# First stage and delta projections in one block, the rotary turn on VectorE, convolution taps in two groups

**Profile.** The page is one execution under the profiler, slowest core; times in us unless marked ns, Lnnn a source line. Parts: engine busy times, 40 slices in busy tenths (PEclk is TensorE's granted clock), DMA queues, the critical chain, the costliest instruction groups (busy, mean ns, idle before and its releaser), DMA issues. The chain is left out here.

```text
span 2687.1 us, 55812 instructions
## 1 busy us (share of the span) xinstructions
PE 2490.5 (93%) x23143; PEld 1315.8 (49%) x23143; DVE 1245.7 (46%) x2253; ACT 576.6 (21%) x1130; POOL 567.0 (21%) x758
## 2 busy tenths in 40 slices
PE   5999968888999799889999999998899999999996
PEld 3444457776444477534444444444444443343342
DVE  4444456664882588456773321246323232222231
ACT  3333223222111477511111121033000000000000
POOL 0011145552210100121110111000233332322332
PEclk8999968999999899999999999999899999999998
DMA  7011010000100000211333331152669899868633
GB/s 251 24 31 31 17 43 12 19 20 27 62 16 0 16 1 1 54 34 29 89 87 86 94 118 39 60 203 86 235 244 395 330 376 397 306 241 310 213 88 82
DMA packets 198525, 320.35 MB, mean 119 GB/s; under 512 B 13600, under 2 KB 135943, under 8 KB 198119
## 3 DMA queue, kind: packets, MB, share of 16 engines
q1 hardware_dynamic: 183175, 294.11, 30.4%
q0 software_dynamic: 15168, 23.60, 4.0%
HBM read 299.63 MB, written 22.50 MB: 120 GB/s over the span
## 5 line engine op out<-in xcount | busy, mean ns | idle before, releaser
L1090 PE MATMUL p_w<-hT,w_c 128*128 128x512 f32 (+1 forms) x640 | 251.8, 552 | 0.0
L2905 DVE STREAM_TRANSPOSE rows_turned<-rows 128x256 f32<-128x256 f32 x74 | 33.0, 445 | 450.8 <-PE p_gate_up L3022 450.8
L3022 PE MATMUL p_gate_up<-region,rowsT 128*32 128x512 f32 x1688 | 189.6, 592 | 2.7 <-DMA region<-in_w_up 2.7
L3059 ACT ACTIVATE sigmoid<-p_gate_up 128x256 f32<-128x256 f32 x73 | 28.1, 385 | 740.3 <-PE p_gate_up L3022 740.3
L1090 PEld LDWEIGHTS p_w<-hT,w_c 128*128 128x128 f32 x640 | 120.2, 190 | 128.4 <-issue 117.5
L2379 DVE SCALAR_TENSOR_TENSOR region<-gated,taps,region 128x1024 f32<-128x1024 f32 x120 | 156.9, 1307 | 3.8
L3022 PE MATMUL p_gate_up<-hT,rowsT 128*32 128x512 f32 x1232 | 144.7, 608 | 9.4 <-DVEq L3064 3.9
L2991 POOL DMA_INDIRECT sum_rows<-y,rows_to_add x73 | 117.6, 1611 | 151.3 <-DVE y L3086 144.5
L2147 PE MATMUL p_part<-hT,w_gate 128*128 128x512 f32 x288 | 128.1, 594 | 0.0
L946 DVE TENSOR_REDUCE part_max<-p_scores 128x1 f32<-128x512 f32 (+3 forms) x128 | 105.2, 822 | 36.9 <-PE p_scores L810 32.2
L3022 PEld LDWEIGHTS p_gate_up<-region,rowsT 128*32 128x32 f32 x1688 | 59.6, 110 | 117.7 <-issue 111.1
(11 more groups left out here) (446 smaller groups left out, 4375.9 us busy)
## 6 DMA issues: line engine op xcount, KB each, us to landing
region<-in_w_down SPq DMA_DIRECT2D x48, 512.0 KB
region<-in_w_gate SPq DMA_DIRECT2D x42, 512.0 KB
region<-in_w_up SPq DMA_DIRECT2D x42, 512.0 KB
hT<-in_w_gate SPq DMA_DIRECT2D x35, 512.0 KB
hT<-in_w_up SPq DMA_DIRECT2D x35, 512.0 KB
w_b<-in_w_mod SPq DMA_DIRECT2D x32, 512.0 KB
hT<-in_w_down SPq DMA_DIRECT2D x30, 512.0 KB
w_unit<-in_w_gate SPq DMA_DIRECT2D x27, 512.0 KB
```

The source lines that it names most:

```text
L1090: last = nc.tensor.matmul(p_w[i % 5][:, 0:size], w[n][:, c, :], k.hT[:, c, at:at + size], start=(c == 0), stop=(c == KD - 1))
L2905: nc.vector.transpose(k.xm[:, :, :].rearrange("p c t -> p (c t)"), k.xg[:, :]).then_inc(s("x_taken"), 1)
L3022: last = nc.tensor.matmul(p_gu[part, :].rearrange("p (m c r) -> p m c r", m=2, r=BLK), xT[:, c, :], unit[:, :, j], start=(c == 0), stop=(c ...
L3059: nc.scalar.activation(sg[:, :], p_gu[:, 0:W], ACT.Sigmoid).then_inc(s("sigmoid"), 1)
```

**Starting point.**

| what | value |
| --- | --- |
| median of three runs | 2692.24 us (2688.21 to 2695.15) |
| profiled execution, its span | 2688.99 us, 2687.1 us |
| busy in the span | PE 2490.5, DVE 1245.7, ACT 576.6, POOL 567.0 us |
| DMA, 0 to 20, 20 to 40, 40 to 60 us | share 0.79, 1.04, 0.58; 292, 392, 160 GB/s |
| granted clock, the same stretches | 1.00, 0.94, 0.59 |
| `qkv`, 675 to 850 us | PE 175.00 busy, DVE 130.30, POOL 32.06 |
| `branches`, 1180 to 1240 us | PE 51.91 busy of 60, granted clock 0.94 |

**Computes.**

```python
sh1, sc1, ... = split(silu(c) @ w_mod + b_mod, 6)         # context: the same with c_ctx
p_lat = (rms_norm(x, norm1_w) * (1 + sc1) + sh1) @ w_in   # all branches' columns
p_ctx = (rms_norm(ctx, norm1_w) * (1 + csc1) + csh1) @ w_in[:, :CTX_COLS]
# attention: q, k normalized per head; latent q, k get the axial rotary turn
def rope_rotate(x, cos, sin):                             # halves of 16 within 32 channels
    x1, x2 = split(x, 2, axis=-1)
    return concatenate([x1 * cos - x2 * sin, x2 * cos + x1 * sin], axis=-1)
# conformer: depthwise convolution, 31 taps over 512 channels
y = a * sigmoid(g); y = depthwise_conv(y, conv_dw_w) + conv_dw_b
# gated delta rule: q, k, v, z and 16 thin columns (beta, decay) of w_in, then a chunked scan
```

**Change tried.**

`prepare` and `delta_in` become `front`, one block. Vectors load from ScalarE's queue, the other small ones behind two token tiles; latent tiles 2 to 5 come first, then the context's, then the rest. The modulation sums are turned one by one, and three parts of `hT` are modulated as their tiles come, by ScalarE (three channels) and VectorE (five), in one instruction each with scale and shift; the thin projections wait part by part. `qkv` has five banks `p_q`. VectorE turns by a 32x32 transpose, two products with exchanged halves, and a transpose back; the table of sines holds signs and is turned likewise. The twelve early taps become six and six.

```diff
@@ rope_table
-        out[p, 0], out[p, 1] = np.cos(ang), np.sin(ang)
+        out[p, 0], out[p, 1] = np.cos(ang), np.sin(ang) * (-1.0 if p % 32 < 16 else 1.0)
+    out[:, 1] = out[:, 1].reshape(4, 32, SEQ // 32, 32).transpose(0, 3, 2, 1).reshape(P, SEQ)
@@ qkv
+        def halves(t, i):
+            return t.rearrange("p (b u n) -> p b u n", u=2, n=16)[:, :, i, :]
-        p_q = [k.ps(st, f"p_q{i}", [P, 512]) for i in range(3)]
+        NB = 5
+        p_q = [k.ps(st, f"p_q{i}", [P, 512]) for i in range(NB)]
-        p_r = [k.ps(st, f"p_r{i}", [P, 512]) for i in range(2)]
...
-                        nc.tensor.matmul(p_r[r % 2][:, :], k.c("rot"), qn[r % 2][:, :], start=True, stop=True) \
-                            .then_inc(s("turned"), 1)
...
-                        after(dve, "turned", r)
+                        after(dve, "normed", m)
+                        ch.run(nc.vector.transpose(qT32[:, :], qn[r % 2][:, :]))
+                        nc.vector.tensor_tensor(halves(sined[:, :], 0), halves(qT32[:, :], 1),
+                                                halves(rope[:, 1, pos:pos + 512], 0), ALU.mult)
+                        ch.run(nc.vector.tensor_tensor(halves(sined[:, :], 1), halves(qT32[:, :], 0),
+                                                       halves(rope[:, 1, pos:pos + 512], 1), ALU.mult))
                         after(dve, "roped", r - 1)
-                        nc.vector.tensor_tensor(t2[:, :], p_r[r % 2][:, :], rope[:, 1, pos:pos + 512], ALU.mult) \
-                            .then_inc(s("sined"), 1)
-                        after(dve, "sined", r)
+                        ch.run(nc.vector.transpose(t2[:, :], sined[:, :]))
                         after(dve, "cosed", r)
@@ front
+    BY_ACT = 3
+    ORDER = [2, 3, 4, 5, 0, 1, 6, 7, 8, 9]
+    SUMS_AFTER = [1, 3, 5, 7]
+    MODULATED = [(LATENT[0], 0, 4), (slice(0, CTX), 1, 6), (LATENT[1], 0, 10)]
+    LOADS = ["x0", "x1", "w0", "x2", "x3", "w1", "x4", "x5", "w2", "x6", "x7", "w3", "x8", "x9"]
...
+                for j in range(10):                     # TensorE
+                    turn(j)
+                    if j == 1:
+                        turn_vectors()
+                        pe.wait_ge(f("silu_ready"), 1)
+                    elif j == 4:
+                        spread_rows()
+                    if j - 1 in SUMS_AFTER:
+                        turn_sums(SUMS_AFTER.index(j - 1))
+                    if j in SUMS_AFTER:
+                        sums(SUMS_AFTER.index(j))
...
+                            if 4 * c + j < BY_ACT:      # TensorE, thin projections
+                                modulated_by_act(pe, i, 4 * c + j)
+                            else:
+                                modulated_by_dve(pe, i, 4 * c + j)
...
+                for j in range(9):                      # VectorE
+                    norm(j)
+                    if j:
+                        store(j - 1)
+                    if j == 1:
+                        vectors_ready()
+                    elif j == 2:
+                        rows_ready()
...
+                mod_ready()
+                norm(9)
+                modulate(0)
+                store(8)
+                modulate(1)
+                store(9)
+                modulate(2)
@@ branches
-    TAPS_EARLY = [0, 12, 12, 12]
+    TAPS_EARLY = [(0, 0), (6, 6), (6, 6), (6, 6)]
...
-                    convolve(done, done + TAPS_EARLY[i])
-                    done += TAPS_EARLY[i]
+                    convolve(done, done + TAPS_EARLY[i][0])
+                    done += TAPS_EARLY[i][0]
                     dve.wait_ge(s("glu_copied"), 3 * i + 3)
...
                     V.tensor_tensor(y[:, i, PAD:PAD + H], c11, c21, ALU.mult).then_inc(s("gated"), 1)
+                    convolve(done, done + TAPS_EARLY[i][1])
+                    done += TAPS_EARLY[i][1]
```

More of the change, by code:

```diff
@@ L511, in qkv @@
         t1 = [k.sb(st, f"cosed{i}", [P, 512]) for i in range(2)]
-        t2 = k.sb(st, "sined", [P, 512])
+        qT32, sined = k.sb(st, "qn_turned", [P, 512]), k.sb(st, "sined", [P, 512])
+        t2 = k.sb(st, "sined_back", [P, 512])
+        def halves(t, i):
+            return t.rearrange("p (b u n) -> p b u n", u=2, n=16)[:, :, i, :]
         behind_v = HEADS * (SEQ + TOK) + TOK // P * BW
@@ L559, in project @@
                         pe.wait_ge(s("load_k" if which else "load_q"), 16 * (m // NP + 1))
-                    after(pe, "normed", m - 3)
+                    after(pe, "normed", m - NB)
                     for c in range(KD):
-                        last = nc.tensor.matmul(p_q[m % 3][:, 0:size], w[which][:, c, :], k.hT[:, c, at:at + size],
+                        last = nc.tensor.matmul(p_q[m % NB][:, 0:size], w[which][:, c, :], k.hT[:, c, at:at + size],
                                                 start=(c == 0), stop=(c == KD - 1))
@@ L571, in sum_squares @@
                         .then_inc(s("summed"), 1)
-                def turn(m):
-                    r = turn_of(m)
-                    if r is not None:
-                        after(pe, "normed", m)
-                        after(pe, "sined", r - 2)
-                        nc.tensor.matmul(p_r[r % 2][:, :], k.c("rot"), qn[r % 2][:, :], start=True, stop=True) \
-                            .then_inc(s("turned"), 1)
                 def sum_outputs(i):
@@ L589, in _ @@
                         sum_squares(m - 1)
-                    turn(m - 2)
                     if m % NP in (0, 3):
@@ L594, in values @@
                 def values(t):
-                    if t < 3:
-                        after(pe, "normed", M - 3 + t)
+                    if t < NB:
+                        after(pe, "normed", M - NB + t)
                     else:
-                        after(pe, "v_stored", t - 3)
+                        after(pe, "v_stored", t - NB)
                     for c in range(KD):
-                        last = nc.tensor.matmul(p_q[(M + t) % 3][:, :], k.hT[:, c, t * P:(t + 1) * P], wv[:, c, :],
+                        last = nc.tensor.matmul(p_q[(M + t) % NB][:, :], k.hT[:, c, t * P:(t + 1) * P], wv[:, c, :],
                                                 start=(c == 0), stop=(c == KD - 1))
@@ L608, in _ @@
                         sum_squares(M - 1)
-                        turn(M - 2)
             @block.scalar
@@ L616, in square @@
                     after(act, "summed", m - 2)
-                    nc.scalar.activation(sq[m % 2][:, 0:size], p_q[m % 3][:, 0:size], ACT.Square) \
+                    nc.scalar.activation(sq[m % 2][:, 0:size], p_q[m % NB][:, 0:size], ACT.Square) \
                         .then_inc(s("squared"), 1)
@@ L638, in store_values @@
                     act.wait_ge(s("v_projected"), t + 1)
-                    nc.scalar.activation(k.v[:, t, :], p_q[(M + t) % 3][:, :], ACT.Copy).then_inc(s("v_stored"), 1)
+                    nc.scalar.activation(k.v[:, t, :], p_q[(M + t) % NB][:, :], ACT.Copy).then_inc(s("v_stored"), 1)
                 square_outputs(0)
@@ L685, in norm @@
                         dst = qn[r % 2][:, :]
[L686 removed]
                         after(dve, "cosed", r - 2)
                     wc = k.col("kn_w" if which else "qn_w")
[L689 removed]
+                    nc.vector.scalar_tensor_tensor(dst, p_q[m % NB][:, 0:size], wc, rinv[:, 0:size], ALU.mult,
                                                    ALU.mult).then_inc(s("normed"), 1)
@@ L1000, in _, with front @@
                             norm(i)
-def delta_in(k):
+def front(k):
     nc, dr = k.nc, k.dram
+    BY_ACT = 3
+    ORDER = [2, 3, 4, 5, 0, 1, 6, 7, 8, 9]
+    SUMS_AFTER = [1, 3, 5, 7]
+    LATENT = [slice(CTX, CTX + 512), slice(CTX + 512, TOK)]
+    MODULATED = [(LATENT[0], 0, 4), (slice(0, CTX), 1, 6), (LATENT[1], 0, 10)]
+    LOADS = ["x0", "x1", "w0", "x2", "x3", "w1", "x4", "x5", "w2", "x6", "x7", "w3", "x8", "x9"]
     CHUNKS = [(0, CTX, 2), (CTX, 512, 262), (CTX + 512, 512, 774)]
@@ L1013, in delta_in @@
     FOLD = [(2, 512), (3, 428)]
+    BETA = [CHUNKS[1], CHUNKS[0], CHUNKS[2]]
     per = {"load_w0": 1, "load_w1": 1, "load_w2": 1, "load_w3": 1, "projected": 10, "raw": 8, "z_sigmoid": 2,
@@ L1018, in delta_in, with f @@
         s, w, w16 = k.din_signals, k.w_c, k.w_beta
+        def f(name, n=None):
+            return k.din_signals("front_" + name, n)
         raw = [k.sb(st, f"raw{i}", [P, RAW]) for i in range(2)]
@@ L1032, in delta_in, with bank, piece @@
         first_rows = k.first_rows()
-        p_w = [k.ps(st, f"p_w{i}", [P, 512]) for i in range(5)]
-        p_s = k.ps(st, "p_sum", [P, 1536])
-        p_b = p_s[:, 0:160]
+        banks = k.ps(st, "banks", [P, 8 * 512])
+        def bank(i, n=1):
+            return banks[:, 512 * i:512 * i + 512 * n]
+        p_w = [bank(i) for i in range(5)]
+        p_s = bank(5, 3)
+        p_b = p_s[:, 0:160]
+        p_row, p_vec, p_mod, p_x = [bank(0), bank(1)], bank(2), bank(3), [bank(4, 2), bank(6, 2)]
+        wm = k.w_mod
+        X_BUFS = 4
```

(193 more changed lines are left out.)

210 lines of the change are left out of this document (removed).

**Forecast.** TensorE was taken to bound the kernel at all three places, or to wait there for something the change moves. Front -14, rotary turn -13 and taps -12 sum to -39 us: 2653 us, range 2635 to 2674, chance of faster 0.93.

**After the run.** New time over old: 0.9879, so faster.

The changed kernel takes 2657.88 us (median of four runs, 2650.89 to 2663.85) against 2690.22 us of the kernel before beside it: 32.3 us less, ratio 0.9879, 95% interval 0.9847 to 0.9910. The profiled execution took 2659.95 us, its span is 2658.1 us.

The account below looks back on a forecast made before the run.

Parts of the forecast that it names:

- Taps: Early taps: six in a row instead of twelve remove most of TensorE's 12.6 us wait and about 4 us slower matmuls: -12 us.
- Front: Before the first large projection: 7 us from overlapping the modulation, some 7 from earlier token tiles and modulation factor: -14 us.
- Rotary turn: Rotary stage: 16 rotation matmuls costing TensorE 16.3 us go, VectorE gains 27 to 34 us net: counted as -13 us.
- VectorE's extra load: Rotary stage: 10.9 us of products go, transposes (27 us) and half-width products (11 to 18) come: 27 to 34 us net.
- let it lag by some 15 us: Rotary stage: five banks instead of three, and the value projections behind, allow VectorE a lag of some 15 us.
- The strongest way to slower: Rotary transposes and products at twice the estimate give back some 30 us; with front token tiles still held, about 2702 us.

**Why the prediction was nearly right, and where it was off.**

The kernel was forecast at 2653 us and took 2657.88: 32.3 us less than before, where 39 were forecast. Three gains that hardly touch each other cause it. Splitting the early taps gave 15.4 us between the two profiles (with the old taps put back alone the kernel took 2673.92 us, and that stretch 18.0 us more). The joined front brought the first large projection 13.0 us forward. Moving the rotary turn gave 6.6 us. With each part put back alone, the ratios to the kernel before give the taps 16 us, the turn 11 and the front 8, 35 in all, each to within several us. That the sum came so near is in part luck: the taps gave 3.4 us more than counted and the rotary turn 6.4 less.

**Taps: forecast -12, measured -15.4.** The mechanism was right. Twelve taps in a row kept VectorE from the combinations that free TensorE's banks; with six, TensorE's 12.6 us of waits vanished and 1.0 us for ScalarE came in their place. The rest is TensorE's clock: with waits, the granted clock was 0.92 from 1175 to 1215 us and the 24 matmuls behind them lasted 756 ns; without, they last 592 ns. The term was counted too low, as "most" of 16.6 us, where nearly all came back.

**Front: forecast -14, measured -13.0.** Both parts were there: the modulation ended at 54.98 instead of 60.67 us, and what stood behind it shrank from 11.3 to 4.0 us, since the thin projections ran while later parts were modulated. Of the 5.7 us in the modulation's end, the token tiles gave 2.5 (the last was stored at 52.58 instead of 55.06 us); the rest is that 2.4 instead of 5.6 us of modulation came behind that tile. With the old front put back alone its large projections began at 68.9 us, so 9.8 to 13.2 us is the honest size at that place; the timed runs put the gain in the whole kernel at about 8 us, too coarse to tell whether some of it is lost on the way.

**Rotary turn: forecast -13, measured -6.6.** This is the term that failed, in two steps. First, the rotation matmuls' busy time of 16.3 us was taken as their cost. Their records overlap the next ones: a record of two passes lasts 1.02 us, but the next work starts 0.86 us after its start, so 16 cost 13.7 us. With the sine products left out the stretch from the first q projection to the first scores took 216.4 us, 13.8 less than before: that is the whole gain to be had, and the 13 counted were nearly all of it.

Second, and more: VectorE's extra load came out as forecast (27 to 34 us; 29.2 measured), by luck, since transposes cheaper than assumed (22.6 us, not 27) and an add that got 6.8 us cheaper made up for dearer products (24.3 us, not 11 to 18). But five banks and the value projections were said to "let it lag by some 15 us" at next to no cost. They don't. VectorE was busy 118.1 of 120 us from 680 to 800 us, and its lag reached TensorE as a wait of 3.55 us; the two groups of matmuls behind it ran 1.8 us slower, and the stage's first piece of q took 8.80 us instead of 7.10. These make the 7.1 us between 216.5 (the 230.2 before, less 13.7) and 223.6. The 1.7 us at the start is clock, not load: 0.80 was granted over that piece, against 1.00 in the kernel before, and the same 8.80 us came with the old turn put back, but 7.11 with VectorE's turn behind the old front. It came in five of six profiles with the joined front and in neither with the old one; whether the front has a part in it is not shown. Between profiles that start alike, VectorE's turn gave 8.3 us (231.9 to 223.6, slow starts) and 10.0 us (230.2 to 220.2, fast starts): that is its own size, where 13 were counted.

The wait showed at ScalarE's square, which stood behind a root waiting 14.5 us for VectorE. That order was not the cause: with the root moved one piece later the wait vanished there, and 3.5 us of waits for banks came up at the value projections (222.4 us in all, against 223.6). The load itself was: cutting GpSimd's overlapping products took 10.3 us off VectorE and removed the wait (218.0 us). The largest part of that load stayed as it was, and no run cut it: 24 reciprocals of 128x512, some 3.34 us each, took VectorE 80.3 us before the change and after it. No run varied the number of banks by itself either.

**What was left over.** The delta rule, unchanged, took 4.7 us more in the changed kernel's profile. The profiles show no effect of the change in it: it took 274.0 and 283.6 us with the old front, and with the joined one 274.1 to 282.8 in six profiles, 278.8 and 278.1 on average. The strongest way to slower that was named, transposes and products at twice the estimate, did not come: a transpose of 512 columns took 0.71 us (forecast 0.85), though the half products took 0.76 instead of 0.35 to 0.55. Its price of 2702 us does not follow from its own terms: 2653 us with 30 for TensorE's wait and even all 14 of the front added are 2697.

**What to carry to other kernels.**

Work moved off a bottleneck engine saves that engine's pace, the spacing of starts and not the busy sum (13.7 us here, not 16.3). It saves all of it only where the engine that takes the work has room: here VectorE was busy 118.1 of 120 us, and 8.3 to 10.0 us were left. So sum the second engine's work over that stage, what another engine's accesses add to it included, before counting on buffers to hide it. Reordering another engine's queue moved the wait (3.5 us came up elsewhere); less work on VectorE removed it. Whether more banks would hide such a lag is not shown. A long chain of side work between two hand-offs to the bottleneck engine is worth splitting, and the gain is the wait and the clock behind it: 15.4 us from 12.6 us of waits.

**What the runs showed of the hardware.**

VectorE's products of two SBUF operands are stretched by GpSimd's. Timeline of the changed kernel, where both meet:

```profile
760.11 1.27 POOL L436 TENSOR_TENSOR cosed<-qn,rope 128x512 f32<-128x512 f32 x1 [6.83 <-DVE qn L461]
...
760.68 0.98 DVE L470 TENSOR_TENSOR sined<-qn_turned,rope 128x256 f32<-128x256 f32 x1
...
761.34 1.45 POOL L441 TENSOR_TENSOR oT<-oT,half_region 128x512 f32<-128x512 f32 x1
...
761.59 1.49 DVE L472 TENSOR_TENSOR sined<-qn_turned,rope 128x256 f32<-128x256 f32 x1
...
770.15 0.41 DVE L472 TENSOR_TENSOR sined<-qn_turned,rope 128x256 f32<-128x256 f32 x1
```

The same product takes 0.41 us alone, 0.98 behind a cosine product (L436) and 1.49 behind a gating product (L441): it ends some 0.3 us after GpSimd's. With GpSimd's products cut to 8 columns the means fell from 839 and 681 to 459 and 418 ns. The cost goes to whichever two-operand instruction comes next: before the change it was the add (1121 ns against 692 after), and with no sine products the add again (951 ns). The transposes, with one operand, kept 0.70 to 0.71 us throughout. The Trainium skill, "SBUF — State Buffer", section "Who interferes with whom", says that a VectorE instruction with two SBUF inputs contends with a GpSimd instruction that reads SBUF, and that the order of issue decides which one blocks; the trace agrees, with the numbers above: VectorE's product, started behind GpSimd's, ends behind it.

An unchanged stage of short matmuls with many waits, the delta rule, spread over 9.6 us in eight profiles. Its mean granted clock was 0.90 in the two longest (282.8 and 283.6 us) and 0.93 in the two shortest (274.0 and 274.1), but 0.93 also at 279.7 us, so the clock is not all of it. A difference of a few us in one profile's delta rule says nothing about a change.
